# Multiplying the gate into half of the weight columns of two output projections, on GpSimd

## What was changed

GpSimd gets a helper that multiplies a landed unit in place by the upper 512 columns of the gate. It does so for units 2 and 3 of "rg_out" and of "att_out", and ScalarE waits for that product, and no longer for the transfer alone, before it makes the high part of these units. The residual of the upper columns in these two stages is then one addition from the bank into `x` (two pieces per stage). The counter that told of another GpSimd operation (`x_bias`, 4 steps) is renamed and shared.

```diff
+WEIGHED = [BASE[stage] + n for stage in ("rg_out", "att_out") for n in (2, 3)]
...
+            def weigh_unit(u):
+
+                n = landing(u)
+                pool.wait_ge(landed[n % N_LAND], 32 * (n // N_LAND + 1))
+                w = w_land[n % N_LAND][:, :].rearrange("p (k n) -> p k n", k=4)
+                pool.tensor_tensor(w, w, gate[:, D // 2:D].unsqueeze(1).broadcast_to([P, 4, D // 2]),
+                                   ALU.mult).then_inc(sem("gate_applied"), 1)
...
             load_gate("rg_out", gate)
             pool.wait_ge(sem("rg_gates"), len(RG_GROUPS))
             load_job(16, mod[1], D, range(2))
+            pool.wait_ge(sem("gate_in"), gate_landed("rg_out"))
+            weigh_unit(WEIGHED[0])
+            weigh_unit(WEIGHED[1])
             pow_tiles("n_kv")
...
             load_gate("att_out", gate)
+            pool.wait_ge(sem("gate_in"), gate_landed("att_out"))
+            weigh_unit(WEIGHED[2])
+            weigh_unit(WEIGHED[3])
             pool.wait_ge(sem("a_s"), 2 * A_HEADS)
...
-                act.wait_ge(landed[n % N_LAND], at(32 * (n // N_LAND + 1), i, 32))
+                if u in WEIGHED:
+                    act.wait_ge(sem("gate_applied"), 2 * NT + WEIGHED.index(u) + 1)
+                else:
+                    act.wait_ge(landed[n % N_LAND], at(32 * (n // N_LAND + 1), i, 32))
...
-            def residual(c, t, b, wait):
+            def residual(c, t, b, wait, weighed=False):
 
                 cols = slice(512 * c, 512 * c + 512)
+                if weighed:
+                    dve.wait_ge(*wait)
+                    dve.tensor_tensor(x[:, t, cols], x[:, t, cols], bank[b][:, :], ALU.add).then_inc(sem("xres"), 1)
+                    return
...
-                residual(1, 0, 2, seen("part", stage, 2))
+                weighed = base + 2 in WEIGHED
+                residual(1, 0, 2, seen("part", stage, 2), weighed)
                 residual_late(0, 1, 1, (s_used, base + 2), lambda: tile_mean(after, 0, 2))
-                left = [(1, 1, 3, (s_used, base + 4))]
+                left = [(1, 1, 3, (s_used, base + 4), weighed)]
```

More of the change, by code:

```diff
@@ L680, in _ @@
                 t, cols = n // 2, slice(512 * (n % 2), 512 * (n % 2) + 512)
-                pool.tensor_tensor(x[:, t, cols], x[:, t, cols], bias_rows[:, cols], ALU.add).then_inc(sem("x_bias"), 1)
+                pool.tensor_tensor(x[:, t, cols], x[:, t, cols], bias_rows[:, cols], ALU.add).then_inc(sem("gate_applied"), 1)
             load_job(9, ada[1], 5 * D, range(2, 4))
@@ L1810, in dense_residual @@
                 if stage == "pw2":
-                    dve.wait_ge(sem("x_bias"), 2 * NT)
+                    dve.wait_ge(sem("gate_applied"), 2 * NT)
                     split_lo(base + 3)
```

## What the kernel has to compute

```python
def second_block(x, c, ...):
    cs = silu(c)
    for layer in range(2):
        shift, scale, gate = split(cs @ mod_w[layer] + mod_b[layer], 3)
        h = modulate(rmsnorm(x, norm_g[layer]), shift, scale)
        if layer == 0:
            y = rglru_mixer(h, ...)     # ends: (hs * silu(g)) @ w_out     -> stage "rg_out"
        else:
            k, v = shared_kv(x, ...)    # rmsnorm(x), then @ w_kv          -> stage "kv"
            y = moba_mixer(h, k, v, ..) # ends: (o * silu(g)) @ w_out      -> stage "att_out"
        x = x + gate * y
    return rmsnorm(x, final_norm_g)
```

## Baseline

| | |
|---|---|
| time, median of 3 runs (lowest to highest) | 919.52 us (919.44 to 920.06) |
| the profiled execution: its own time, its span | 921.5 us, 919.8 us |
| busy: TensorE matmul, VectorE, ScalarE, GpSimd | 97%, 78%, 51%, 15% |
| granted TensorE clock over the span | 0.994 |
| VectorE, low part of a unit, 128x2048, mean of 107 | 2304 ns |
| VectorE, step of a job sum, 128x1024, mean of 112 | 1290 ns |
| ScalarE, high part of a unit, 128x2048, mean of 107 | 1916 ns |
| GpSimd issues the load of the "rg_out" gate; median to landing | at 736.53 us; 4.1 us |
| GpSimd has issued two transfers after it | at 741.17 us |
| GpSimd issues the load of the "att_out" gate; median to landing | at 855.16 us; 4.2 us |

### One profiled run, no edit

The page is one execution under the profiler, slowest core; times in us unless marked ns, Lnnn a source line. Parts: engine busy times, 40 slices in busy tenths (PEclk is TensorE's granted clock), DMA queues, the critical chain, the costliest instruction groups (busy, mean ns, idle before and its releaser), DMA issues.

```text
span 919.8 us, 12498 instructions
## 1 busy us (share of the span) xinstructions
PE 888.2 (97%) x4399; PEld 699.9 (76%) x4399; DVE 713.0 (78%) x1056; ACT 471.9 (51%) x790; POOL 135.4 (15%) x202
## 2 busy tenths in 40 slices
PE   4999999999999999999989999999999999999997
PEld 1787766777888888778767888888877887877885
DVE  1597798788768768889788778678699898877585
ACT  2553258564444444473285434434445876545762
POOL 0100130315000120032211220020001210001000
PEclk9899999999999999999999999999999999999999
DMA  9997761479998898757736898898876555794101
GB/s 348 363 399 290 261 235 40 164 244 339 400 337 272 305 331 279 242 189 240 246 136 229 303 349 296 273 336 295 286 249 217 173 182 207 246 386 161 55 24 47
DMA packets 121325, 229.37 MB, mean 249 GB/s; under 512 B 8699, under 2 KB 64734, under 8 KB 121274
## 3 DMA queue, kind: packets, MB, share of 16 engines
q1 hardware_dynamic: 94800, 141.38, 43.7%
q0 software_dynamic: 24304, 86.49, 26.7%
q10 hardware_dynamic: 2170, 0.84, 0.3%
HBM read 227.60 MB, written 1.08 MB: 249 GB/s over the span
## 4 chain that ended last, share of the span: by engine, by line
PE 77%; DVE 13%; issue 4%; ACT 4%; DMA 2%; SPq 0%; POOL 0%; DVEq 0%; ACTq 0%
PE bank L2262 22%; PE bank L2264 21%; PE bank L2263 21%; DVE w_lo L1366 2%; DVE job_sum L1383 1%; PE bank L2939 1%; DMA w_land<-ada_w_dram 1%; DVE mx L1668 1%; PE bank L2336 1%; PE bank L2714 1%; DVE x L1445 1%; PE bank L2389 1%; ACT xfull L1154 1%; PE bank L2302 1%; DVE tmp L1444 1%
## 5 line engine op out<-in xcount | busy, mean ns | idle before, releaser
L2262 PE MATMUL bank<-w_hi,xT_hi 128*128 128x512 f32 x780 | 312.8, 401 | 4.8 <-DVE xT_lo L1514 2.2
L2264 PE MATMUL bank<-w_hi,xT_lo 128*128 128x512 f32 x780 | 304.5, 390 | 0.0
L2263 PE MATMUL bank<-w_lo,xT_hi 128*128 128x512 f32 x780 | 304.0, 390 | 0.0
L1366 DVE TENSOR_TENSOR w_lo<-w_land,w_hi 128x2048 fp32r<-128x2048 f32 x107 | 246.0, 2304 | 67.3 <-ACT w_hi L743 67.1
L743 ACT ACTIVATE w_hi<-w_land 128x2048 fp32r<-128x2048 f32 x107 | 204.7, 1916 | 93.8 <-PE bank L2264 92.9
L2262 PEld LDWEIGHTS bank<-w_hi,xT_hi 128*128 128x128 f32 x780 | 146.7, 188 | 41.7 <-issue 6.3
L2264 PEld LDWEIGHTS bank<-w_hi,xT_lo 128*128 128x128 f32 x780 | 146.4, 188 | 31.6
L2263 PEld LDWEIGHTS bank<-w_lo,xT_hi 128*128 128x128 f32 x780 | 146.8, 188 | 27.6
L1383 DVE SCALAR_TENSOR_TENSOR job_sum<-a_land,silu_c,job_sum 128x1024 f32<-128x1024 f32 x112 | 144.5, 1290 | 6.5 <-DMA a_land<-ada_w_dram 2.4
L2262 PE MATMUL bank<-w_hi,hT_hi 128*128 128x512 f32 x164 | 64.9, 396 | 0.5 <-DVE w_lo L1366 0.5
L572 POOL DMA_DIRECT2D a_land<-ada_w_dram x40 | 29.0, 726 | 242.4 <-DVE job_sum L1383 212.6
(11 more groups left out here) (381 smaller groups left out, 1159.7 us busy)
## 6 DMA issues: line engine op xcount, KB each, us to landing
w_land<-ffn_w_dram SPq DMA_DIRECT2D x132, 512.0 KB, 5.5
a_land<-ada_w_dram POOLq DMA_DIRECT2D x40, 1024.0 KB, 6.0
a_land<-mod_w_dram POOLq DMA_DIRECT2D x24, 1024.0 KB, 5.7
w_land<-od_pw_w_dram SPq DMA_DIRECT2D x24, 512.0 KB, 4.6
w_land<-ev_w_in_dram SPq DMA_DIRECT2D x20, 512.0 KB, 11.2
w_land<-ada_w_dram SPq DMA_DIRECT2D x16, 512.0 KB, 11.4
a_land<-kv_mod_w_dram POOLq DMA_DIRECT2D x8, 1024.0 KB, 6.7
w_land<-rg_w_in_dram SPq DMA_DIRECT2D x16, 512.0 KB, 5.9
```

Source lines behind the costliest of these rows:

```text
L1366: dve.tensor_tensor(w_lo[PLACE[u]][:, :], w_land[n % N_LAND][:, :], w_hi[PLACE[u]][:, :].bitcast(F32), ALU.subtract).then_inc(s_lo, 1)
L2262: pe.matmul(dst, hi, whi, start=start, stop=False)
L2263: pe.matmul(dst, hi, wlo, start=False, stop=False)
L2264: return pe.matmul(dst, lo, whi, start=False, stop=stop)
```

## Timing with the edit

New time over old: 1.0166, so slower.

The changed kernel took 935.36 us (median of 4 runs, 934.51 to 936.04), the kernel before 919.67 us in the same comparison (919.44 to 920.06). The ratio is 1.0166, with a 95% interval of 1.0153 to 1.0178: 15.7 us slower. The profiled execution took 936.04 us with a span of 934.4 us, against 919.8 us for the span before, so the two traces differ by 14.6 us and can be laid side by side; the profiled execution of the kernel before, of 921.5 us, was itself 1.8 us above the median.

The account below looks back on a forecast made before the run. TensorE was taken to bound the kernel, without slack against VectorE around "rg_out". The sum was 919.5 - 1.5 (products saved) + 3.5 (loss at "rg_out") + 0.7 (attention) = 922.2 us, range 917.6 to 926.0.

Parts of the forecast that it names:

- No slack at the first projection: Around "rg_out", whatever VectorE loses between 741 and 758 us reaches TensorE in full.
- Four gate products fewer: Products of 0.7 us leave VectorE: 0.53 and some 0.2 us saved at "rg_out", 0.73 at the end; about 1.5 together.
- From nearly 2 us that VectorE lost beside four GpSimd operations of 128x512, some 3.5 us are lost beside two units: Before the low parts of "rg_out", GpSimd's products slow busy VectorE by 3.5 us, estimated from one 7.54 us stretch.
- Two products take some 15 us: At "rg_out" GpSimd multiplies two units from 741.2 to about 756 us, in time for the high parts.
- The attention loses 0.7 us: In "att_out" the products run from about 859.4 us beside small VectorE operations and four half low parts, costing 0.7 us.
- The other side: VectorE hardly feels GpSimd or idle time absorbs the loss: 917.8 us or little less; chance of over 0.2% faster 0.15.

## Looking back

### Why the prediction was wrong

The kernel became slower, as forecast, but by 15.7 us (919.67 to 935.36 us) where 2.7 us were forecast. **The main cause: each GpSimd product of 128x2048 is one instruction of some 5 us, and a VectorE operation with two inputs in SBUF that comes while it runs stands still until it ends.** Two such operations of 128x256, 0.75 us together before, took 9.58 us beside the first two products, and two half low parts (subtractions of 128x1024 that give the low part of half a unit of weights) took 5.06 and 4.60 us instead of 1.22 beside the other two. By the two traces 8.83 us were lost ahead of the first output projection and 7.77 us in the attention. With all but four columns of the product taken away, and every wait and the new residual kept, the kernel took 918.06 us, 2.4 us less than the kernel before (920.48 us there).

Point by point:

- *No slack at the first projection: what VectorE loses before the high part of unit 2 (ScalarE's rounding of the first gated weight unit) reaches TensorE in full.* Right. The high part came 8.74 us later, TensorE waited 5.67 us, and what was lost stayed lost up to the next stage, less what the shorter residual gave back.
- *Four gate products fewer are worth about 1.5 us.* Nearly right: by the traces 1.23 us at the first projection, where 0.7 were forecast, and 0.72 us behind the last matrix product, where 0.73 were; the kernel with almost no product was 2.4 us faster than the one before.
- *From nearly 2 us that VectorE lost beside four GpSimd operations of 128x512, some 3.5 us are lost beside two units.* This is the step that failed: 8.83 us were lost. The 2 us were themselves too few, since a step of 128x1024 in the same stretch, which I left out, took 1.77 us instead of 0.75: some 2.9 us were lost there. Above all I read a low part of 3.27 us instead of 2.30 as a slowdown, and let it grow with GpSimd's time. It was a wait for the rest of one GpSimd operation of 1.3 us, after which the low part ran at full speed and GpSimd waited for it. The durations said so: the slowest of those four operations took 3.33 us and the fastest 1.28, and the 2.05 us between them are nearly the 2.29 us of one low part. In the trace of the changed kernel the same low part took 2.29 us and the four operations 8.55 us in place of 7.54. What is lost is a wait for the rest of an instruction, not a share of GpSimd's time, so it depends on what VectorE has ready. Ahead of the first projection VectorE had short operations with two inputs in SBUF one behind another, and each that came during the product waited for a GpSimd instruction: two whole units cost 8.83 us, and the same product in quarters of 128x512, the length that I had read, still 8.6 us. In the attention, where gaps lie between such operations, it was the length that counted.
- *Two products take some 15 us.* Too long: 10.34 and 10.08 us. The 7.54 us that I scaled held waits for VectorE. In the new stretches VectorE got one such operation in between the two products, so GpSimd waited only about 1 us in each (10.34 and 10.08 us against twice the shortest product, 4.59 us), and VectorE paid.
- *The attention loses 0.7 us, since VectorE has small operations and four half low parts there.* It lost 7.77 us, for only two operations had to meet the products to lose 7.2 us (5.06 + 4.60 - 2 x 1.22). With the products in quarters of 128x512 the attention lost 0.65 us. That this is near the 0.7 us is luck: the estimate knew of no wait, and at that same length the first stretch lost 8.6 us where 3.5 were forecast.
- *The other side: short operations and scans hardly feel GpSimd.* The reverse: with products in quarters, each operation of 0.40 us and each scan of 0.68 us beside them took about 1.05 us more. A short operation that meets a GpSimd product loses as many microseconds as a long one: beside whole units those of 128x256 lost 4.4 us each, the half low parts 3.8 and 3.4 us.

That the high parts wait for the product was never the cause: the first two products ended at 751.45 us, and ScalarE came to the first of these units at 767.10 us; the other two ended at 876.63 us, and ScalarE came there at 906.23 us. Nor is it a shared bandwidth: the same product in quarters moves the same elements, but the attention lost 0.65 us in place of 7.77, and the kernel took 927.75 us (ratio to before 1.0077, interval 1.0058 to 1.0096, against 1.0166 with whole units).

The Trainium skill has the rule, on its page "SBUF — State Buffer", section "Who interferes with whom": VectorE and GpSimd share one port pair under an exclusive lock, "held for the full instruction" in the words of its section "Terms"; a VectorE operation with two SBUF inputs contends with a GpSimd instruction that reads SBUF, one with at most one SBUF input outside the fast two-port modes does not. The traces agree: 0.42 us became 4.85 us for the first kind, and a reduction from PSUM kept its 0.41 us while a product ran. A step with one large SBUF input that took 1.77 us in place of 0.75 was held up too; whether it ran in such a fast mode no run here shows. The page "GPSIMD Engine Reference", section "3.1 Elementwise — side-by-side cycle accounting", gives 4497 ns for a two-input float32 operation of 2048 elements; the shortest product here took 4594 ns.

What stays open is how the 7.77 us in the attention divide. The two half low parts took 7.2 us longer, but not all of that reached TensorE: behind its two waits (3.00 and 2.66 us) TensorE went on 13.60 us later than in the kernel before (878.65 against 865.05 us), where its lag had been 7.5 us. It then came to a later product, with no wait in between, 15.28 us late (882.57 against 867.29 us). In that stretch its granted clock was 0.62 (878 to 882 us), against 1.00 in the kernel before. So the stops themselves held TensorE up by some 6.1 us and the lower clock that followed them by some 1.7 us; what would be left at full clock was not tried alone.

### What to carry to other kernels

Moving work from VectorE to GpSimd is no gain while VectorE is on the path with operations that read two tensors from SBUF: some 2 us given back by four operations fewer were bought here with four stops of 3.4 to 4.4 us. Before such a move, look for the length of the single GpSimd instruction, and for the kind of VectorE operations beside it and how densely they follow one another. Products cut into pieces of about 1.3 us were almost free beside half low parts that start 2 to 3 us apart (0.65 us lost in place of 7.77), and cost nearly as much as whole ones beside a dense run of short operations (8.6 us in place of 8.83). A VectorE operation that takes many times its usual duration, with no idle time in front, can be a wait that the trace counts as work, as these four were.

### What the runs showed that was not expected

- The engines took turns: with the products in quarters of 128x512, one VectorE operation came between two GpSimd operations, eight times in a row, each 1.05 us longer than alone. The scans with their two inputs in SBUF take part (1.75 us in place of 0.68).
- The wait goes both ways: two GpSimd products, each cut down to four columns, took 0.35 us together, and 1.53 us where the first came while a low part of VectorE was running.
- TensorE's clock fell after the longest of these waits. The view of stretches of the changed kernel (columns: from and to, length; busy us of TensorE's matmuls, of its weight loads, of VectorE, ScalarE and GpSimd with their instruction counts; granted clock; DMA share and GB/s):

```profile
751.00:756.00 5.00, 0.18 (x1) 0.00 (x0) 5.00 (x11) 0.17 (x1) 0.45 (x1) 1.00 0.00 0
756.00:761.00 5.00, 4.15 (x10) 3.35 (x11) 4.64 (x13) 4.16 (x7) 0.00 (x0) 0.51 0.00 0
761.00:766.00 5.00, 5.00 (x24) 4.18 (x23) 4.85 (x9) 1.84 (x4) 0.00 (x0) 0.81 0.06 20
766.00:771.00 5.00, 5.00 (x24) 4.14 (x23) 3.48 (x7) 4.64 (x5) 0.00 (x0) 1.00 0.60 193
```

After 5.67 us without work it stood at the lower of its levels, 1.2 GHz, for some 6 us, and a product of 128x512 took 0.63 us instead of 0.39. In this stage that cost nothing that can be seen: VectorE set the pace, and TensorE's wait for the next low part that it needed was 0.53 us afterwards, against 0.47 before. In the attention the clock stayed at 1.00 behind a wait of 3.00 us and fell to 0.50 (880 to 882 us) behind a second one of 2.66 us, and there it did cost time.
